# A decoder layer on one core: its first six projection blocks, taken 128 contraction channels at a time

## The chip, the cores and the metric

The kernel runs on one core of one Trainium2 chip. The metric is the device time of one execution in microseconds (us); lower is better. PE is the matrix engine (TensorE), DVE the vector engine, ACT the scalar engine, POOL the GpSimd engine, and SP the engine whose queue issues most transfers (DMAs).

## The reference, cut to what matters

One layer over 256 tokens of width 1024, all in fp32:

```
ada = silu(c) @ w_ada + b_ada              # (1, 6*1024)
sh1, sc1, gt1, sh2, sc2, gt2 = split(ada, 6)
h    = x * (1 + sc1) + sh1                 # 256 x 1024
proj = h @ w_in                            # split into qa ka va | hq hf hi hg | ga gb
ya, yb = attention(qa, ka, va), gated_recurrence(hq, hf, hi, hg)
mixed = sigmoid(ga) * (ya @ w_branch_a) + sigmoid(gb) * (yb @ w_branch_b)
x  = layer_norm(alpha * x + gt1 * (mixed @ w_out))
h2 = x * (1 + sc2) + sh2
y  = peer(h2)      # top-16 of 16384 experts per head: gelu(h2 . u_e), then a weighted sum of v_e
out = layer_norm(alpha * x + gt2 * y)
```

The first projection cannot start before `sh1` and `sc1` are known, and these need 2048 columns of `w_ada` (8 MB), summed over 1024 channels.

## The kernel before, in words

**Matmuls.** Every fp32 product is made of three passes of a rounded type: an operand is split into a high part (a copy into the rounded type, `split_hi`, on ACT) and a low part (raw minus high, `split_lo`, on DVE or POOL), and `three` issues high x high, low x high and high x low. A matmul here has a 128x128 stationary operand and 256 moving columns.

**Blocks.** The projections, branches, output projection and query projection are 34 blocks (`b` = 0 to 33) of 256 weight columns, each over all 1024 channels: 48 matmuls of 256 columns. HF, HQ and HI are blocks 0 to 5, the gate of the recurrence 6 and 7, then attention and gates to 21, the branches 22 to 25, the output projection 26 to 29 (WOUT), the query projection 30 to 33. A block's weights come as two pieces of 512 KB through a ring of four slots, `raw`, `w_hi`, `w_lo`. SP loads piece m when piece m-4 has its low part (`lo_ready`); ACT splits it when PE has used piece m-4 (`piece_used`); PE takes it after the low part. Blocks use two banks of PSUM in turn (natural ones a second pair too), and PE starts block b when the result of block b-2 has been taken by ACT or DVE.

**adaLN.** `w_ada` is taken as 48 tiles of 128 channels x 1024 columns through four slots. DVE adds each, times the channel's silu(c), onto a row of accumulators (`sum_ada`, L960). The first 16 tiles (the first third: sh1 and sc1) come ahead of everything. When they are summed, PE sums over the partitions with 16 one-column matmuls (L692), DVE makes h from x (L982), ACT and DVE split it (`a_hi`, `a_lo`), and PE starts block 0. The other 32 tiles are loaded and summed beside blocks 2 to 24, by the list in `ada_at`. Gate 1 and the second modulation are summed over the partitions ahead of and after block 26, gate 2 after block 27 (L800); gate 2 then goes by a DVE copy of one row and a POOL transfer to memory, and is read back, broadcast, near the end.

**After the blocks.** The U stage multiplies h2 with all expert rows `u` (128 pieces), DVE picks the top 16 and builds a gate matrix W beside it, and the V stage multiplies W with `v` (128 pieces of twelve 512-column matmuls, L905, ring of four as above, with W split by ACT and DVE, L1299). A residual and a layer norm end the kernel.

Each engine runs its instructions in the order of its program, written out by hand; a wait holds up everything behind it on that engine. The lines that the steps below touch most:

```python
for c in range(2 * KC):                                   # PE, L688 on
    if c % KC == 0:
        pe.wait_ge(ada_done, c + KC)
    last = nc.tensor.matmul(px[0][:, c:c + 1], acc[:, 0, c * P:(c + 1) * P], ones_col[:, :],
                            start=True, stop=True)
last.then_inc(mod1_ready, 1)
...
dve.wait_ge(hi_ready, m + 1)                              # DVE, split_lo
```

Of the kernel before, what the change touches and what calls it, by code (L numbers as in the profile page):

```python
# [5 lines left out]
P = 128  # L6
F32 = mybir.dt.float32
# [32 lines left out]
UP = 2 * NA  # L40
# [5 lines left out]
POOL_LO = range(4, 24)  # L46
# [3 lines left out]
ADA_TILES = 6 * D // ADA_W * KC  # L50
ADA_THIRD = ADA_TILES // 3


def ada_tile(t):

    third, r = divmod(t, ADA_THIRD)
    k, half = (r % KC, r // KC) if third == 0 else divmod(r, 2)
    return third, k, half
# [8 lines left out]
def ada_at(b):  # L67

    first = ADA_THIRD
    out = []  # L70
    for x in range(2, BRANCH + 3):
        n = 0 if x == 21 else 2 if x % 2 == 0 and x < 22 else 1
        if x == b:
            out = list(range(first, first + n))
        first += n
    assert first == ADA_TILES
    return out


def layer(nc, xT_d, x_d, c_d, w_ada_d, b_ada_d, ws_d, lb_d, norm_g_d, ln1_g_d, ln1_b_d, ln1_cols_d,  # L80
          keys_d, u_d, v_d, ln2_g_d, ln2_b_d, x1_d, gt2_d, out_d):
    with ExitStack() as ctx:
# [36 lines left out]
        mod1 = small("mod1", 2 * KC)  # L119
        mod2 = small("mod2", 2 * KC)  # L120
# [15 lines left out]
        ginv = small("ginv", TT * PH)  # L136

# [33 lines left out]
        gt2_row = sb("gt2_row", AR + 5120, [D])  # L171
# [47 lines left out]
        px = [bank("px0"), bank("px1"), bank("px2"), bank("px3")]  # L219

# [11 lines left out]
        small_landed, xT_landed, norm_landed = sem("small_landed"), sem("xT_landed"), sem("norm_landed")  # L232
        bias_landed = [sem(f"bias_landed{g}") for g in range(3)]
# [6 lines left out]
        mod1_ready, h_ready = sem("mod1_ready"), sem("h_ready")  # L240
# [11 lines left out]
        gt1_done, gt2_done, mod2_done, gt1_ready, gt2_ready = (sem(s) for s in (  # L252
            "gt1_done", "gt2_done", "mod2_done", "gt1_ready", "gt2_ready"))
# [6 lines left out]
        gt2_spilled, x1_spilled = sem("gt2_spilled"), sem("x1_spilled")  # L260
# [24 lines left out]
        def _(sp):  # L285
# [18 lines left out]
            def load_bias(g):
                sp.wait_ge(acc_cleared, g + 1)
                sp.dma_start(acc[0:1, g % 2], b_ada_d[0:1, g * 2 * ADA_W:(g + 1) * 2 * ADA_W]) \
                    .then_inc(bias_landed[g], 16)
# [3 lines left out]
            for t in range(2):  # L311
                load_ada(t)
            load_bias(0)
            for t in range(2, ADA_THIRD):
                load_ada(t)
            sp.dma_start(xT[:, :, :], xT_d.rearrange("(k p) t -> p k t", p=P)).then_inc(xT_landed, 16)
            load_block(0)
            load_block(1)
            load_bias(1)
            sp.dma_start(norm_g[:, :], norm_g_d.partition_broadcast(P)).then_inc(norm_landed, 16)  # L320
            for b in range(2, NA):
                load_block(b)
# [23 lines left out]
        def _(pool):  # L346
# [13 lines left out]
            for g in range(2):  # L360
                nc.gpsimd.memset(acc[:, g], 0.0).then_inc(acc_cleared, 1)
# [38 lines left out]
            pool.wait_ge(gt2_ready, 1)  # L400
            pool.dma_start(gt2_d, gt2_row[0:1, :]).then_inc(gt2_spilled, 16)
# [9 lines left out]
            pool.wait_ge(gt2_spilled, 16)  # L411
# [4 lines left out]
            pool.dma_start(gt2_b[:, :], gt2_d.rearrange("a n -> (a n)").partition_broadcast(P)).then_inc(end_landed, 16)  # L416
# [3 lines left out]
            pool.wait_ge(end_landed, 48)  # L420
# [7 lines left out]
        def _(act):  # L428
# [10 lines left out]
            def take_query(r):  # L439
                act.wait_ge(piece_used, 2 * (WQ + r) + 2)  # L440
# [4 lines left out]
            act.wait_ge(small_landed, 32)  # L445
            nc.scalar.activation(c_sig[:, :], c_col[:, :], ACT.Sigmoid).then_inc(c_sig_ready, 1)

            for b in range(NA):
                split_hi(2 * b)
                split_hi(2 * b + 1)  # L450
                if b == 0:
                    for half in range(2):
                        q = slice(half * KC // 2, (half + 1) * KC // 2)
                        act.wait_ge(h_ready, half + 1)
                        copy(a_hi[:, q], xT[:, q]).then_inc(act_hi, 1)
                e = b - 2
                if e >= 0:
                    s = e % 2
                    act.wait_ge(piece_used, 2 * e + 2)
                if HF <= e < HF + 2:  # L460
                    r = e - HF
                    nc.scalar.activation(lf[:, r * 512:(r + 1) * 512], pw[s][:, :], ACT.Sigmoid).then_inc(act_took, 1)
                if HQ <= e < HQ + 2:
                    r = e - HQ
                    nc.scalar.activation(qh[:, r * 512:(r + 1) * 512], pw[s][:, :], ACT.Sigmoid).then_inc(sig_done, 1)
                if HI <= e < HI + 2 or VA <= e < VA + 2:
                    dst, r = (vh, e - HI) if e < VA else (va, e - VA)
                    copy(dst[:, 0, r * 256:(r + 1) * 256], pw[s][:, 0:256])
                    copy(dst[:, 1, r * 256:(r + 1) * 256], pv[s][:, 0:256]).then_inc(act_took, 1)
                if HGATE <= e < HGATE + 2:  # L470
                    r = e - HGATE
                    for t, src in enumerate((pw[s], pv[s])):
                        last = nc.scalar.activation(sgh[:, t, r * 256:(r + 1) * 256], src[:, 0:256], ACT.Sigmoid)
                    last.then_inc(sig_done, 1)
# [172 lines left out]
        def _(pe):  # L647
# [29 lines left out]
            def rows_piece(b, h, x_hi, x_lo):  # L677

                hi, lo = (w.rearrange("p (k c) -> p k c", k=KC // 2) for w in weights(2 * b + h))
                for t, bk in enumerate((pw[b % 2], pv[b % 2])):  # L680
                    q = slice(t * P, (t + 1) * P)
                    last = three(bk[:, 0:256],
                                 [(x_hi[:, 4 * h + k, q], x_lo[:, 4 * h + k, q], hi[:, k], lo[:, k])
                                  for k in range(KC // 2)], start=h == 0, stop=h == 1)
                last.then_inc(piece_used, 1)


            pe.wait_ge(consts, 1)  # L688
            for c in range(2 * KC):
                if c % KC == 0:  # L690
                    pe.wait_ge(ada_done, c + KC)
                last = nc.tensor.matmul(px[0][:, c:c + 1], acc[:, 0, c * P:(c + 1) * P], ones_col[:, :],  # L692
                                        start=True, stop=True)
            last.then_inc(mod1_ready, 1)

            def after(b):
# [84 lines left out]
                if b == WOUT - 1:  # L781
                    pe.wait_ge(ada_done, ADA_TILES)
                    pe.wait_ge(pT_ready, HEADS)
                    for half in range(2):
                        last = nc.tensor.matmul(px[half][:, :], ones_pp[:, :], acc[:, 1, half * 512:(half + 1) * 512],
                                                start=True, stop=True)
                    last.then_inc(gt1_done, 1)
                if b == WOUT:
                    pe.wait_ge(ya_copied, HEADS // 2)
                    for c in range(KC):  # L790
                        nc.tensor.matmul(px[2][:, c:c + 1], acc[:, 1, ADA_W + c * P:ADA_W + (c + 1) * P],
                                         ones_col[:, :], start=True, stop=True)
                    for c in range(KC):
                        last = nc.tensor.matmul(px[2][:, KC + c:KC + c + 1], acc[:, 0, c * P:(c + 1) * P],
                                                ones_col[:, :], start=True, stop=True)
                    last.then_inc(mod2_done, 1)
                if b == WOUT + 1:
                    pe.wait_ge(gt1_ready, 1)
                    for half in range(2):
                        last = nc.tensor.matmul(px[half][0:1, :], ones_col[:, :],  # L800
                                                acc[:, 0, ADA_W + half * 512:ADA_W + (half + 1) * 512], start=True, stop=True)
                    last.then_inc(gt2_done, 1)

            for b in range(NA):
                for h in range(2):
                    m = 2 * b + h
                    pe.wait_ge(lo_ready, m + 1)
                    if h == 0 and b >= 2:
                        pe.wait_ge(dve_took if b - 2 in DVE_EVAC else act_took, evac_count(b - 2))
                    if b < BRANCH and b not in NATURAL:  # L810
                        columns_piece(m, pw[b % 2][:, h * T:(h + 1) * T], halves=0 if m == 0 else None)
# [5 lines left out]
                    elif b < WOUT:  # L817
                        if b == BRANCH and h == 0:
                            pe.wait_ge(act_lo, 4)
                        if b < BRANCH + 2 and h == 1:  # L820
                            pe.wait_ge(act_hi, 4)
                        columns_piece(m, (pw, pv)[h][b % 2], act_chunk=HG * h, chunks=HG, cols=2 * P)
                    else:
# [8 lines left out]
                        columns_piece(m, pw[b % 2][:, h * T:(h + 1) * T], halves=4 if m == 2 * WQ else None)  # L832
# [83 lines left out]
            for v in range(NK - RING):  # L916
# [3 lines left out]
                last.then_inc(piece_used, 1)  # L920
            for t in range(TT):
# [8 lines left out]
        def _(dve):  # L930
# [32 lines left out]
            dve.wait_ge(small_landed, 32)  # L963
# [449 lines left out]
```

## Time and profile before

| | |
|---|---|
| median of three runs | 1105.98 us (1104.92 to 1107.73) |
| profiled execution | 1107.95 us, its span 1106.2 us |
| PE busy | 1034.2 us, 93% of the span |
| DVE busy | 733.4 us |
| ACT busy | 495.1 us |
| POOL busy | 388.0 us |
| moved by DMA | 204.90 MB, mean 185 GB/s |

The span is the time from the first to the last instruction in the trace; the time of the execution has a little around it. Busy times are sums over the instructions of an engine; a matmul's duration includes its way through the array, so matmuls overlap, and their pace is read from start to start.

### The profile page before, as it was taken

The numbers are of one execution on the slowest core, as the hardware profiler recorded it, in microseconds if no ns is written. First come the engines' busy times: TensorE is split into PE (matmuls) and PEld (weight loads), VectorE is DVE, ScalarE is ACT, GpSimd is POOL, SyncE is SP. The second block draws the span as 40 slices with busy tenths as digits, with TensorE's granted clock in tenths as the row PEclk, the third lists the DMA queues.
The fourth block names the chain that finished last, engine by engine and source line by source line (L and its number), as shares of the span: only waits on it lengthen the run. The fifth ranks groups of instructions, "written<-read, shape, count | busy, mean of one in ns | idle before, by whom it ended". The sixth has DMA issues, their size and how long they took to land.

```text
span 1106.2 us, 18066 instructions
## 1 busy us (share of the span) xinstructions
PE 1034.2 (93%) x7078; PEld 960.9 (87%) x7078; DVE 733.4 (66%) x1548; ACT 495.1 (45%) x744; POOL 388.0 (35%) x181
## 2 busy tenths in 40 slices
PE   1499899798799999999999999999999999999995
PEld 1499898697799999999999999998888888888884
DVE  6687998786469805955666676776555665555556
ACT  1346454642344445454434334345444555444551
POOL 3023532200067877886666666630001000000002
PEclk9999999898799999999999999999999999999998
DMA  8789775554345555554444444436667765565660
GB/s 279 268 293 311 250 255 163 172 171 141 107 152 174 176 184 173 181 183 152 152 135 135 150 137 135 151 107 225 196 193 258 259 193 193 198 192 193 191 191 38
DMA packets 58186, 204.90 MB, mean 185 GB/s; under 512 B 6643, under 2 KB 8691, under 8 KB 58099
## 3 DMA queue, kind: packets, MB, share of 16 engines
q1 hardware_dynamic: 56806, 199.03, 54.8%
q0 software_dynamic: 1296, 4.72, 1.1%
q8 instruction: 56, 0.92, 0.3%
q14 instruction: 28, 0.23, 0.1%
HBM read 201.63 MB, written 2.10 MB: 184 GB/s over the span
## 4 chain that ended last, share of the span: by engine, by line
PE 88%; DVE 6%; DMA 2%; ACT 1%; issue 1%; POOL 1%; SPq 0%; DVEq 0%; ACTq 0%
PE px L905 31%; PE pw L651 15%; PE pw L652 15%; PE pw L653 15%; PE px L877 5%; DMA ada<-in_w_ada 2%; DVE acc L960 1%; PE pv L651 1%; PE pv L652 1%; PE pv L653 1%; DVE w_lo L948 1%; POOL w_lo L357 1%; PE px L843 1%; DMA acc<-in_b_ada 0%; DVE xT L982 0%
## 5 line engine op out<-in xcount | busy, mean ns | idle before, releaser
L430 ACT ACTIVATE w_hi<-raw 128x1024 fp32r<-128x1024 f32 x324 | 342.0, 1057 | 414.0 <-PE px L905 160.9
L357 POOL TENSOR_TENSOR w_lo<-raw,w_hi 128x1024 fp32r<-128x1024 f32 x148 | 363.8, 2459 | 262.1 <-ACT w_hi L430 180.0
L651 PE MATMUL pw<-a_hi,w_hi 128*128 128x256 f32 x1376 | 400.2, 291 | 18.6 <-DVE a_lo L991 12.6
L652 PE MATMUL pw<-a_lo,w_hi 128*128 128x256 f32 x1376 | 392.2, 285 | 0.0
L653 PE MATMUL pw<-a_hi,w_lo 128*128 128x256 f32 x1376 | 392.1, 285 | 0.0
L948 DVE TENSOR_TENSOR w_lo<-raw,w_hi 128x1024 fp32r<-128x1024 f32 x176 | 215.1, 1224 | 179.7 <-ACT w_hi L430 174.5
L651 PEld LDWEIGHTS pw<-a_hi,w_hi 128*128 128x128 f32 x1376 | 266.9, 194 | 21.2 <-issue 14.6
L652 PEld LDWEIGHTS pw<-a_lo,w_hi 128*128 128x128 f32 x1376 | 267.2, 194 | 0.1
L653 PEld LDWEIGHTS pw<-a_hi,w_lo 128*128 128x128 f32 x1376 | 266.7, 194 | 0.0
L905 PE MATMUL px<-w_lo,ws_hi 128*128 128x512 f32 x512 | 157.7, 389 | 0.0
L905 PE MATMUL px<-w_hi,ws_lo 128*128 128x512 f32 x512 | 157.6, 389 | 0.0
L905 PE MATMUL px<-w_hi,ws_hi 128*128 128x512 f32 x512 | 157.6, 389 | 0.0
L905 PEld LDWEIGHTS px<-w_hi,ws_lo 128*128 128x128 f32 x512 | 96.1, 188 | 20.0
L905 PEld LDWEIGHTS px<-w_lo,ws_hi 128*128 128x128 f32 x512 | 96.1, 188 | 19.9
L905 PEld LDWEIGHTS px<-w_hi,ws_hi 128*128 128x128 f32 x512 | 96.1, 188 | 19.8
L1291 DVE TENSOR_TENSOR W<-px,W 128x248 f32<-128x248 f32 (+31 forms) x64 | 34.9, 546 | 81.6 <-ACT W L430 81.4
L422 POOL TENSOR_TENSOR z<-z,ln_g 128x1024 f32<-128x1024 f32 x1 | 2.3, 2338 | 246.9 <-DVE z L1356 246.9
L1281 DVE TENSOR_SCALAR oh_i<-pv,idx 128x128 f32<-128x128 f32 x256 | 86.9, 401 | 0.0
L960 DVE SCALAR_TENSOR_TENSOR acc<-ada,sc_col,acc 128x1024 f32<-128x1024 f32 x48 | 71.2, 1500 | 7.8 <-DMA ada<-in_w_ada 5.2
L877 PE MATMUL px<-oh_j,oh_i 128*128 128x128 f32 x512 | 67.6, 275 | 0.0
L877 PEld LDWEIGHTS px<-oh_j,oh_i 128*128 128x128 f32 x512 | 62.8, 192 | 0.0
L1299 DVE TENSOR_TENSOR ws_lo<-W,ws_hi 128x256 fp32r<-128x256 f32 x128 | 53.3, 418 | 0.0
(288 smaller groups left out, 929.2 us busy)
## 6 DMA issues: line engine op xcount, KB each, us to landing
raw<-in_u SPq DMA_DIRECT2D x128, 512.0 KB, 3.6
raw<-in_v SPq DMA_DIRECT2D x128, 512.0 KB, 4.5
raw<-in_ws SPq DMA_DIRECT2D x68, 512.0 KB, 4.9
ada<-in_w_ada SPq DMA_DIRECT2D x48, 512.0 KB, 6.3
xT<-in_xT SPq DMA_DIRECT2D x1, 1024.0 KB, 9.0
x_nat<-in_x SPq DMA_DIRECT2D x1, 1024.0 KB, 4.9
x_spill<-x POOLq DMA_DIRECT2D x1, 1024.0 KB, 6.2
x_b<-x_spill POOLq DMA_DIRECT2D x1, 1024.0 KB, 7.3
```

The lines of the kernel that those rows point to most:

```text
L357: nc.gpsimd.tensor_tensor(w_lo[:, m % RING], raw[:, m % RING], w_hi[:, m % RING].bitcast(F32), ALU.subtract) \
L430: return nc.scalar.activation(out, in_, ACT.Copy, **kw)
L651: nc.tensor.matmul(out, lh, rh, start=start and x == 0, stop=False)
L652: nc.tensor.matmul(out, lh, rl, start=False, stop=False)
L653: last = nc.tensor.matmul(out, ll, rh, start=False, stop=stop and x == len(pairs) - 1)
L877: last = nc.tensor.matmul(px[n % 4][:, y * P:(y + 1) * P], oh_i[n % 2][:, y], oh_j[n % 2][:, y], start=True, stop=True)
L905: last = nc.tensor.matmul(px[2 * t + half][:, :], l[:, v % RING, q], r[:, half * 512:(half + 1) * 512], start=v == 0 and x == 0, stop=v == ...
L948: v.tensor_tensor(w_lo[:, m % RING], raw[:, m % RING], w_hi[:, m % RING].bitcast(F32), ALU.subtract).then_inc(lo_ready, 1)
L960: v.scalar_tensor_tensor(a, ada[:, t % ADA_SLOTS], sc_col[:, k:k + 1], a, ALU.mult, ALU.add).then_inc(ada_done, 1)
L1281: last = v.tensor_scalar(oh_i[k][:, y], iota_p, idx[:, 0, t + y:t + y + 1], idx[:, 2, t + y:t + y + 1], ALU.is_equal, ALU.mult)
L1291: v.tensor_tensor(w, px[n % 4][:, :].rearrange("p (t j) -> p j t", t=4)[:, 0:rows], w, ALU.mult) \
L1299: v.tensor_tensor(ws_lo[:, r % RING], W[:, r], ws_hi[:, r % RING].bitcast(F32), ALU.subtract).then_inc(wsplit_lo, 1)
```

## The change

- **Blocks 0 to 5** lose the ring. Their weights and the first third of `w_ada` are laid out by chunk: chunk c holds 128 contraction channels of all six blocks (128 x 1536 weights, 786 KB, three slots `raw1`) and the adaLN columns that give sh1 and sc1 for these 128 channels (1 MB, three slots `ada1`). Per chunk DVE sums the adaLN columns into two halves (`sum_part`, eight operations of 256 columns), PE sums them over the partitions (`mod1`, four one-column matmuls), ACT adds the bias and writes the high part of h and h itself, DVE the low part (`h_lo`), ACT and DVE split the chunk's weights (`split_hi1`, `split_lo1`, two slots), and PE issues the 36 matmuls of the chunk into six PSUM banks. The adaLN sum for chunk c+1 stands on PE behind the fourth block of chunk c.
- Their results are taken by ACT after the loads of blocks 6 and 7 are split.
- The tiles of `w_ada` beside the blocks become 24, from block 6 on (two at every third block).
- **Gate 2** leaves the output projection and the spill to memory. Its eight tiles are loaded and summed by DVE at every fourth piece of V from piece 70 and 72 on, PE sums them over the partitions after piece 112 with four 512-column fp32 matmuls, and DVE adds them to the bias row, which is broadcast by DMA.
- Natural blocks use the two halves of one bank instead of two banks, and are taken with one instruction.

```diff
-UP = 2 * NA
+FIRST = 6
+UP = 2 * (NA - FIRST)
...
-        n = 0 if x == 21 else 2 if x % 2 == 0 and x < 22 else 1
+    for x in range(FIRST, BRANCH + 3):
+        n = 0 if x == 21 else 1 if x % 3 else 2
...
+p1 = [pw[1], pv[0], pv[1], px[1], px[2], px[3]]
...
 # SP
+def load_ada1(c):
+    s = c % CHUNK_SLOTS
+    if c >= CHUNK_SLOTS:
+        sp.wait_ge(part_ready, c - CHUNK_SLOTS + 1)
+    if c < KC - 1:
+        sp.dma_start(ada1[s][:, :, :], ada1_d[c]).then_inc(ada1_landed[s], 16)
+    else:
+        sp.dma_start(ada1[s][:, 0:4], ada1_d[c][:, 0:4]).then_inc(ada1_landed[s], 16)
+        sp.dma_start(ada1[s][:, 4:8], ada1_d[c][:, 4:8]).then_inc(ada1_end_landed, 16)
+def load_raw1(c):
+    s = c % CHUNK_SLOTS
+    if c >= CHUNK_SLOTS:
+        sp.wait_ge(lo1_ready, c - CHUNK_SLOTS + 1)
+    sp.dma_start(raw1[s][:, :], w1_d[c]).then_inc(raw1_landed[s], 16)
...
-for t in range(2):
+load_ada1(0)
+load_x(0)
+load_raw1(0)
+load_raw1(1)
+load_ada1(1)
+load_x(1)
+load_raw1(2)
+load_ada1(2)
+load_x(2)
+for c in range(3, KC):
+    load_raw1(c)
+    load_ada1(c)
+load_block(FIRST)
+load_block(FIRST + 1)
...
 for m in range(UP, VP + NK):
     load_piece(m)
+    r = m - VP
+    if GT2_LOAD <= r < GT2_LOAD + 4 * KC and (r - GT2_LOAD) % 4 == 0:
+        k = (r - GT2_LOAD) // 4
+        if k == 0:
+            sp.wait_ge(piece_used, VP + GT2_ROW)
+        if k >= 2:
+            sp.wait_ge(gt2_summed, k - 1)
+        sp.dma_start(ada2[k % 2][:, :], w_ada_d[k * P:(k + 1) * P, 3 * D:4 * D]).then_inc(ada2_landed[k % 2], 16)
...
 # POOL
-pool.wait_ge(gt2_ready, 1)
-pool.dma_start(gt2_d, gt2_row[0:1, :]).then_inc(gt2_spilled, 16)
...
 # ACT
+def split_hi1(c):
+    act.wait_ge(raw1_landed[c % CHUNK_SLOTS], 16 * (c // CHUNK_SLOTS + 1))
+    if c >= 2:
+        act.wait_ge(chunk_used, c - 1)
+    copy(hi1[c % 2][:, :], raw1[c % CHUNK_SLOTS][:, :]).then_inc(hi1_ready, 1)
+split_hi1(0)
+act.wait_ge(b_cols_ready, 1)
+for c in range(KC):
+    if c + 1 < KC:
+        split_hi1(c + 1)
+    act.wait_ge(x_chunk_landed[0 if c == 0 else 1 if c < 4 else 2], 16)
+    act.wait_ge(mod1_done, c + 1)
+    for s in range(2 * c, 2 * c + 2):
+        last = nc.scalar.activation(mod1[:, s:s + 1], px[0][:, s:s + 1], ACT.Identity, bias=b_cols[:, s:s + 1])
+    last.then_inc(mod1_copied, 1)
+    act.wait_ge(mod1_copied, c + 1)
+    for out in (a_hi, xT):
+        last = nc.scalar.activation(out[:, c], xT[:, c], ACT.Identity, scale=mod1[:, 2 * c + 1:2 * c + 2],
+                                    bias=mod1[:, 2 * c:2 * c + 1])
+    last.then_inc(h_hi_ready, 1)
+split_block(FIRST)
+split_block(FIRST + 1)
+for e in range(FIRST):
+    src = acc_bank(e)
+    act.wait_ge(first_done, e + 1)
...
 # PE
+def mod1(c):
+    pe.wait_ge(part_ready, c + 1)
+    for s in range(2):
+        for i in range(2):
+            last = nc.tensor.matmul(px[0][:, 2 * c + s:2 * c + s + 1], part[c % 2][:, i, s * P:(s + 1) * P],
+                                    ones_col[:, :], start=i == 0, stop=i == 1)
+    last.then_inc(mod1_done, 1)
+mod1(0)
+for c in range(KC):
+    pe.wait_ge(lo1_ready, c + 1)
+    pe.wait_ge(h_lo_ready, c + 1)
+    for b in range(FIRST):
+        last = first_block(b, c)
+        if b == 3 and c + 1 < KC:
+            mod1(c + 1)
+    if c < KC - 1:
+        last.then_inc(chunk_used, 1)
...
-                if b == WOUT + 1:
-                    pe.wait_ge(gt1_ready, 1)
-                    for half in range(2):
-                        last = nc.tensor.matmul(px[half][0:1, :], ones_col[:, :],
...
+                if v == GT2_ADD:
+                    pe.wait_ge(gt2_summed, KC)
+                    for half in range(2):
+                        for s in range(2):
+                            last = nc.tensor.matmul(pw[half][:, :], ones_pp[:, :], gt2_acc[s][:, half * 512:(half + 1) * 512],
...
 # DVE
+def split_lo1(c):
+    dve.wait_ge(hi1_ready, c + 1)
+    if c >= 2:
+        dve.wait_ge(chunk_used, c - 1)
+    v.tensor_tensor(lo1[c % 2][:, :], raw1[c % CHUNK_SLOTS][:, :], hi1[c % 2][:, :].bitcast(F32), ALU.subtract) \
+        .then_inc(lo1_ready, 1)
+def sum_part(c):
+    s = c % CHUNK_SLOTS
+    dve.wait_ge(ada1_landed[s], 16 * (c // CHUNK_SLOTS + 1))
+    if c >= 2:
+        dve.wait_ge(mod1_done, c - 1)
+    for k in range(KC):
...
+def h_lo(c):
+    dve.wait_ge(h_hi_ready, c + 1)
+    v.tensor_tensor(a_lo[:, c], xT[:, c], a_hi[:, c].bitcast(F32), ALU.subtract).then_inc(h_lo_ready, 1)
+sum_part(0)
+split_lo1(0)
+for c in range(KC):
+    if c + 1 < KC:
+        split_lo1(c + 1)
+    h_lo(c)
+    if c + 1 < KC:
+        sum_part(c + 1)
...
-                    if r == 2:
-                        dve.wait_ge(gt2_done, 1)
-                        for half in range(2):
-                            ins = v.tensor_copy(gt2_row[0:1, half * 512:(half + 1) * 512], px[half][0:1, :])
...
+                if r == GT2_ADD + 4:
+                    dve.wait_ge(gt2_done, 1)
+                    dve.wait_ge(gt2_bias_landed, 16)
+                    for half in range(2):
+                        q = slice(half * 512, (half + 1) * 512)
+                        ins = v.tensor_tensor(gt2_b[:, q], pw[half][:, :], gt2_b[:, q], ALU.add)
```

## Rows read from the trace of the kernel before

**Rows 1.** The chain that ended last, by engine, from the page.
```profile
PE 88%; DVE 6%; DMA 2%; ACT 1%; issue 1%; POOL 1%; SPq 0%; DVEq 0%; ACTq 0%
```
**Rows 2.** Windows: stretch, length, busy of PE, PEld, DVE, ACT, POOL, clock, DMA share, GB/s.
```profile
0.00:36.70 36.70, 6.44 (x30) 6.38 (x30) 21.93 (x23) 3.08 (x5) 9.15 (x20) 1.00 0.86 299
106.00:131.00 25.00, 22.15 (x178) 21.34 (x177) 22.67 (x17) 15.25 (x19) 11.12 (x3) 1.00 0.72 243
820.00:1060.00 240.00, 240.00 (x1060) 198.81 (x1059) 142.19 (x181) 120.64 (x178) 3.40 (x6) 1.00 0.63 209
```
**Rows 3.** Timeline of the start: start, duration, engine, line, operation.
```profile
1.72 0.90 SPq L301 DMA_DIRECT2D ada<-in_w_ada  x2
...
33.81 3.58 PE L692 MATMUL px<-ones_col,acc 128*128 128x1 f32 x16 [10.32 <-DVE acc L960]
45.45 0.55 PE L651 MATMUL pw<-a_hi,w_hi 128*128 128x256 f32 x1 [8.07 <-DVE a_lo L991]
...
82.26 0.28 PE L651 MATMUL pw<-w_hi,a_hi 128*128 128x256 f32 x1
```
**Rows 4.** Windows of PE alone over blocks 0 to 5: busy, clock, DMA share, GB/s.
```profile
45.40:82.20 36.80, 36.75 (x288) 1.00 0.87 298
45.40:50.30 4.90, 4.85 (x23) 1.00 0.78 237
```
**Rows 5.** Timeline of ACT and DVE: operations of the sizes nearest to the new ones.
```profile
50.85 1.06 ACT L430 ACTIVATE w_hi<-raw 128x1024 fp32r<-128x1024 f32 x1 [6.09 <-PE pw L653]
51.95 1.23 DVE L948 TENSOR_TENSOR w_lo<-raw,w_hi 128x1024 fp32r<-128x1024 f32 x1 [3.23 <-ACT w_hi L430]
54.69 0.58 ACT L462 ACTIVATE lf<-pw 128x512 f32<-128x512 f32 x1
83.67 0.37 ACT L430 ACTIVATE vh<-pw 128x256 f32<-128x256 f32 x1
212.14 1.91 ACT L549 ACTIVATE sig_a<-sig_a 128x2048 f32<-128x2048 f32 x1
223.24 0.69 DVE L1115 TENSOR_TENSOR mix<-br_a,br_b 128x512 f32<-128x512 f32 x1
248.28 0.42 DVE L1131 TENSOR_TENSOR x<-pw,gt 128x256 f32<-128x256 f32 x1
249.06 0.76 DVE L1134 SCALAR_TENSOR_TENSOR x<-x_nat,x 128x256 f32<-128x256 f32 x2
```
**Rows 6.** The chain that ended last, 236 to 262 us: start, duration, what.
```profile
238.49 1.72 PE px L785 x4
245.95 1.68 PE px L791 x16
...
258.34 1.81 PE px L800 x4
```
**Rows 7.** Windows of PE around pauses: busy, granted clock, DMA share, GB/s.
```profile
203.20:205.20 2.00, 0.03 (x2) 1.00 0.82 242
213.00:214.00 1.00, 0.71 (x3) 0.50 1.08 386
217.00:218.00 1.00, 1.00 (x8) 0.67 0.00 0
248.00:249.00 1.00, 1.00 (x8) 0.69 0.54 217
271.00:272.00 1.00, 0.84 (x8) 1.00 0.45 184
275.00:276.00 1.00, 0.00 (x0) 0.85 0.87 320
```
**Rows 8.** DVE's adaLN multiply-adds, a group of the page: busy, mean ns.
```profile
L960 DVE SCALAR_TENSOR_TENSOR acc<-ada,sc_col,acc 128x1024 f32<-128x1024 f32 x48 | 71.2, 1500 | 7.8 <-DMA ada<-in_w_ada 5.2
```
**Rows 9.** Timeline of PE between 106 and 131 us: two of its pauses, in brackets.
```profile
112.02 0.39 PE L651 MATMUL pw<-a_hi,w_hi 128*128 128x256 f32 x1 [0.80 <-DVE w_lo L948]
...
129.25 0.39 PE L651 MATMUL pw<-w_hi,a_hi 128*128 128x256 f32 x1 [1.36 <-POOL w_lo L357]
```

More of the change, by code:

```diff
@@ L39 @@
 RING = 4
-UP = 2 * NA
+FIRST = 6
+FW = 256 * FIRST
+UP = 2 * (NA - FIRST)
 VP = UP + NK
@@ L45, with used @@
 ENDS_AFTER = (18, GA_U - 2)
-POOL_LO = range(4, 24)
+POOL_LO = range(FIRST, 24)
 ADA_W, ADA_SLOTS = 1024, 4
-ADA_TILES = 6 * D // ADA_W * KC
-ADA_THIRD = ADA_TILES // 3
+ADA_TILES = 3 * KC
+CHUNK_SLOTS = 3
+GT2_ROW, GT2_LOAD, GT2_SUM, GT2_ADD = 60, 70, 72, 112
 def ada_tile(t):
-    third, r = divmod(t, ADA_THIRD)
-    k, half = (r % KC, r // KC) if third == 0 else divmod(r, 2)
-    return third, k, half
+    half, k = (t % 2, t // 2) if t < 2 * KC else (2, t - 2 * KC)
+    return half // 2, k, half
+def used(b, h=1):
+    return 2 * (b - FIRST) + h + 1
 def evac_count(b):
@@ L470, in _ @@
+            for b in range(FIRST + 2, NA):
+                split_block(b)
+                e = b - 2
+                s = e % 2
+                act.wait_ge(piece_used, used(e))
+                if VA <= e < VA + 2:
+                    r = e - VA
+                    copy(va[:, :, r * 256:(r + 1) * 256], pw[s][:, :].rearrange("p (a n) -> p a n", a=TT)).then_inc(act_took, 1)
                 if HGATE <= e < HGATE + 2:
                     r = e - HGATE
-                    for t, src in enumerate((pw[s], pv[s])):
-                        last = nc.scalar.activation(sgh[:, t, r * 256:(r + 1) * 256], src[:, 0:256], ACT.Sigmoid)
@@ L683, in rows_piece @@
                                  [(x_hi[:, 4 * h + k, q], x_lo[:, 4 * h + k, q], hi[:, k], lo[:, k])
-                                  for k in range(KC // 2)], start=h == 0, stop=h == 1)
+                                  for k in range(KC // 2)], start=h == 0 and t == 0, stop=h == 1 and t == 1)
                 last.then_inc(piece_used, 1)
-            pe.wait_ge(consts, 1)
[L689 to L693, printed above, removed]
@@ L694, in _, with first_block @@
-            last.then_inc(mod1_ready, 1)
+            def mod1(c):
[5 more added lines that the diff above has]
+                last.then_inc(mod1_done, 1)
+            def first_block(b, c):
+                hi, lo = (w[c % 2][:, 256 * b:256 * (b + 1)] for w in (hi1, lo1))
+                for s in range(2):
+                    q = slice(s * P, (s + 1) * P)
+                    pair = (a_hi[:, c, q], a_lo[:, c, q], hi, lo) if b in NATURAL else (hi[:, q], lo[:, q], a_hi[:, c], a_lo[:, c])
+                    last = three(p1[b][:, s * T:(s + 1) * T], [pair], start=c == 0 and s == 0, stop=c == KC - 1 and s == 1)
+                if c == KC - 1:
+                    last.then_inc(first_done, 1)
+                return last
```

264 lines of the change are left out of this document (139 added, 125 removed).

## The prediction

> **What bounds the kernel now.** I read the chain of work that ended last first: 88% of it is PE [rows 1], so what counts is when PE starts and where it pauses. The table of windows [rows 2] shows where: until 36.7 us PE has 6.4 us of work while the transfers run at 299 GB/s, from 106 to 131 us it loses 2.85 us, and in the V stage (820 to 1060) it is busy throughout, with DVE at 142 of 240 us. So a microsecond of PE work added in V costs a microsecond, and DVE work added there costs nothing while it stays under PE.
>
> The PE rows of the start [rows 3] give the stage that is rebuilt: the one-column matmuls that sum adaLN's first third end at 37.4, the first projection matmul starts at 45.45, and the first one of block 6 at 82.26. Between these stand the 288 matmuls of 6 blocks [rows 4]. The first 23 took 4.85 us (0.213 each from start to start), the other 265 took 31.9 (0.12 each): the first five microseconds ran at half rate, 1.2 instead of 2.4 GHz. In these windows the granted clock reads 1.00 all the same, so here I go by the pace.
>
> Everything else is counted from one mark, the first matmul of block 6: 82.3 now.
>
> **The new first stage.** Durations of sizes that do not occur are interpolated in [rows 5]. ACT: 512 columns 0.58, 1024 1.06, 2048 1.91, so 1536 columns 1.49. DVE: 512 columns 0.69, 1024 1.23, so 1536 columns 1.77; 256 columns 0.42; two 256-column multiply-adds 0.76, so the eight of one `sum_part` some 3 us. A handover from ACT to DVE took 0.04 (51.91 to 51.95); with two to and from PE I put 0.2 for all.
>
> Start: chunk 0 is released late because DVE's order is `split_lo1(0)`, `split_lo1(1)`, `h_lo(0)`, so the weights of chunk 1 must land first. Up to there 2.75 MB are queued (by the shapes 1.05 for ada1, 0.13 for x, twice 0.79 for weights). The first large load was issued at 1.72 [rows 3]; with a microsecond until bytes flow, an estimate, and 0.299 MB/us they are in at about 12; then 1.49 + 1.77 + 0.42 + 0.2 gives a first matmul at 15.8. That is the gain: 29.6 us earlier than 45.45.
>
> Then the pauses. In iteration c, ACT issues `split_hi1(c+1)` ahead of h(c), and DVE `split_lo1(c+1)` ahead of `h_lo(c)`; both wait for `chunk_used` of c, the end of chunk c-1, since hi1 and lo1 have two slots. Queued behind these waits on ACT and DVE stands h(c), without which PE cannot start chunk c. So from chunk 1 to chunk 6 PE stands still while the weights of the chunk after next are split: 1.49 + 1.77 + 0.42 + 0.2 = 3.9 us, six times, 23.3 us in all. ACT's h(c), two tiny and two 256-column activations (0.37 for one such row, about 1 us in all), runs beside the 1.77 and adds nothing. Chunk 7 has no such split; its h ends about 0.4 us after chunk 6.
>
> PE's work in a chunk is 36 matmuls and a mod1 of four one-column matmuls. Eight of these took 1.68 us at the full clock and 3.58 at half [rows 3, 6], so one mod1 is 0.84 or 1.8. `sum_part(c+1)` (3 us) runs under the 24 matmuls ahead of mod1 (2.9 at 0.12) and hardly shows.
>
> What the clock does decides the size. The granted clock [rows 7] stayed at 1.00 over a pause of 2 us (203.2 to 205.2). It fell 3.9 us after the last dense matmul at 271.8 (275 to 276 reads 0.85) and 2.4 us after dense work gave way to one-column matmuls (245.95; 248 to 249 reads 0.69, though PE counts as busy). It came back 4.4 us after dense work began at 213.3 (217 to 218 reads 0.67). A chunk offers the worst of both: 0.84 of one-column work, 1.4 dense, 3.9 idle. Nothing in the trace shows a pause between 2 and 3.9 alone. I take the value of the nearer row, 3.9: the clock is lost about once a chunk and comes back after some 5 us, so the first 24 matmuls of a chunk run at 0.213.
>
> The Trainium skill (TensorE: Matmul & The Clock Gate, "HAM oscillation — how this bites in real kernels") tells of a loop whose bursts of matmuls are separated by waits and which therefore begins every K tile at the half clock, and advises keeping the K loop contiguous. By that rule the sum is the one below that ends at 96; by the 2 us row alone it would be the one that ends at 83. This case has shown neither yet for such a loop.
>
> Sum with every chunk started at half clock: 24 x 0.213 + 0.84 + 12 x 0.12 + 0.16 drain = 7.55; with its pause 11.45. Six of these from 15.8 give 84.5; chunk 6 without pause but with the late h, 7.8, gives 92.3; chunk 7 36 x 0.12 = 4.3 gives 96.6. Block 6 starts 14.3 us later than now. Bounds: if only chunk 0 starts cold, a chunk is 5.32 + 3.9 = 9.2 and block 6 starts at 15.8 + 11.45 + 5 x 9.2 + 5.6 + 4.3 = 83.2 (+0.9). If in half of the chunks the clock comes back only after mod1, each of those costs 2.1 more (1.8 for 0.84, and 12 matmuls at 0.213): 103 (+21).
>
> **The rest.**
> - Loads of blocks 6 and 7 are queued behind chunk 7's and land under chunks 5 to 7; the six first evacuations (0.58 each on ACT) lie beside blocks 6 and 7, 11.5 us of PE. Nothing, or if that cover fails 2 to 3 us on DVE, which now multiplies out two blocks and shapes f just then.
> - adaLN tiles beside the blocks: 24 instead of 32, and one instead of two at block 10, where DVE's multiply-adds (1.5 us each in the mean [rows 8]) stand ahead of the split that PE waited 0.80 us for at 112.02 [rows 9]. I take -0.8. The pause of 1.36 at 129.25 sits behind block 12, which keeps two tiles. Bounds: 0 to -2.85, all that PE lost there.
> - Gate 2 leaves the output projection: two matmuls, 1.81 us at 258.34 [rows 6], inside a dense stretch of PE: -1.8. The row copy on DVE and POOL's spill go too; the next thing there waits for PE's last block, so they give nothing more.
> - Gate 2 in V: four 512-column fp32 matmuls. Two of that form took 1.72 us [rows 6], so +3.4, paid in full, as PE is the bound. Eight DVE multiply-adds of 1.5, one every fourth piece, lie in DVE's 98 idle us; uncovered they would cost 12. DVE waits for the four matmuls once (3.4 us), behind which the split of piece 117 stands, but that cannot start before PE has used 113. Eight loads of 0.5 MB go onto SP's queue at a DMA share of 0.63; the waits ahead of them are met before SP comes there, so nothing.
> - One evacuation instead of two for the natural blocks, the bias columns, POOL's later clearing of acc (memsets, before blocks begin): nothing, beside PE's matmuls.
>
> Sum: 14.3 - 0.8 - 1.8 + 3.4 = +15.1 us. The profiled execution had 1107.95 us (span 1106.2 and 1.75 around it), which gives 1123.1; against the median of 1105.98 it was 2 us high, so I give 1121.
>
> **Rivals.**
> 1. *Warm loop*: 3.9 us with dense work right ahead is short enough and the clock stays. The 2 us row speaks for it, the 275.7 and 248.4 falls against it. +0.9 - 0.8 - 1.8 + 3.4 = +1.7: about 1108, no change by the bound of 0.3% (3.3 us), which is about what separates a change from none here.
> 2. *Faster, transfers bound*: the splits of c+1 do not hold up chunk c, and chunks follow the loads. It decides if h(c) reaches PE before chunk c-1 ends. 15.7 MB at 0.299 MB/us end at 55; four multiply-adds, mod1, h and chunk 7 add 8: block 6 at 63, -19, about 1088. The order of the statements speaks against it: h(c) is queued behind the waits on both engines.
> 3. *Clock back late*: as in the upper bound, +21, or with the evacuations uncovered +24: 1128 to 1131. The one-column matmuls in the middle of each chunk speak for it; the quick return at 217.7 against.
> 4. *The sums in V uncovered*: another +12 at most; DVE's idle time speaks against it.
>
> **How the numbers follow.** Forecast (cold start in most chunks) 0.70, warm loop 0.14, transfers bound 0.06, clock late 0.09, V uncovered 0.01. The forecast's own range is 1114 to 1127. The 80% range takes in the warm loop with the best of its bounds and the late clock: 1105 to 1131. Slower by over 0.3%: 0.70 + 0.09 + 0.01 and a few of the warm cases, 0.82. Within: the rest of the warm ones, 0.11. Faster: 0.07.
>
> **What would show it.** PE's first projection matmul near 16; six pauses of 3.9 us, each ended by DVE's `a_lo`, with a 1536-column ACT copy and a 1536-column DVE subtraction inside; a granted clock that swings between 0.5 and 1; block 6 near 96; no stall between blocks 6 and 9; four fp32 matmuls, 3.4 us, in V. The prediction is wrong if chunks follow each other at about 6 us, or if the clock holds.

## The result and the profile after

The changed kernel takes 1121.48 us (median of 4 runs, 1121.00 to 1122.01) against 1105.88 for the kernel before in 4 runs beside it: a ratio of 1.0141, 95% interval 1.0126 to 1.0155. It is slower, by 15.6 us; the prediction was 1121. The profiled execution has 1121.86 us and a span of 1120.1.

First the chain of work that ended last, by engine, of the changed kernel:

```profile
PE 89%; DVE 5%; ACT 2%; DMA 1%; issue 1%; POOL 1%; SPq 0%; ACTq 0%; DVEq 0%
```

PE sets the end as before [rows 1]. The windows of all engines (length; busy PE, PEld, DVE, ACT, POOL; clock, DMA share, GB/s) show the early start and the V stage:

```profile
0.00:36.70 36.70, 16.92 (x96) 16.51 (x96) 18.24 (x37) 11.24 (x16) 8.64 (x20) 0.95 0.87 328
820.00:1060.00 240.00, 240.00 (x1060) 198.74 (x1059) 150.63 (x189) 120.18 (x177) 3.42 (x6) 1.00 0.69 227
```

In the first 36.7 us PE now does 16.9 us of work where it did 6.4 [rows 2]. In V it is busy throughout in both kernels, and DVE's 8.4 us more fit under it. The timeline of PE has the two marks, the first projection matmul and the first of block 6 (start, duration, operation; in brackets the idle time ahead of it and what ended that):

```profile
16.76 0.55 PE L734 MATMUL pw<-a_hi,hi 128*128 128x256 f32 x1 [2.24 <-DVE a_lo L1101]
...
95.52 0.28 PE L734 MATMUL pw<-w_hi,a_hi 128*128 128x256 f32 x1
```

Against 45.45 and 82.26 [rows 3]: the first matmul is 28.7 us earlier and block 6 is 13.3 us later. Between the marks lie the eight chunks. Windows of PE alone, each from the first matmul of one chunk to that of the next (length, busy, clock, DMA share, GB/s):

```profile
16.76:28.77 12.01, 8.16 (x45) 1.00 1.02 411
28.77:39.55 10.78, 6.93 (x45) 0.84 0.54 179
39.55:50.32 10.77, 6.92 (x44) 0.84 0.47 170
50.32:61.05 10.73, 6.88 (x44) 0.82 0.80 271
61.05:71.57 10.52, 6.67 (x45) 0.82 0.69 276
71.57:83.49 11.92, 8.07 (x44) 0.75 0.00 0
83.49:91.13 7.64, 6.93 (x45) 0.78 0.00 1
91.13:95.50 4.37, 4.37 (x36) 1.00 0.35 101
```

Length less busy is the pause: 3.85 us six times, 0.71 ahead of chunk 7. The loads are not what holds the chunks: in the longest but the first, 71.57 to 83.49, nothing is transferred. The waits between 16 and 96 us (total, times, longest) name who holds whom, and the timeline of all engines shows one pause from end to end:

```profile
ACT hi L489 <- PE px L736: 49.0, 6, 9.0
...
PE pw L734 <- DVE a_lo L1101: 26.1, 8, 3.9
```

```profile
57.30 1.48 ACT L489 ACTIVATE hi<-raw 128x1536 fp32r<-128x1536 f32 x1 [7.82 <-PE px L736]
...
58.81 1.76 DVE L1076 TENSOR_TENSOR lo<-raw,hi 128x1536 fp32r<-128x1536 f32 x1 [5.74 <-ACT hi L489]
59.12 0.60 ACT L526 ACTIVATE a_hi<-xT,mod 128x256 fp32r<-128x256 f32 x1
59.62 0.59 ACT L526 ACTIVATE xT<-xT,mod 128x256 f32<-128x256 f32 x1
60.49 0.42 DVE L1101 TENSOR_TENSOR a_lo<-xT,a_hi 128x256 fp32r<-128x256 f32 x1
...
61.05 0.55 PE L734 MATMUL pw<-a_hi,hi 128*128 128x256 f32 x1 [3.85 <-DVE a_lo L1101]
```

(`a_hi` and `xT` are ACT's h(c).) Read from the bottom: PE waits for `a_lo`, which stands on DVE behind the 1536-column `lo`, which needs ACT's `hi`, which waited 7.82 us for PE's last matmul of the chunk before. The weights split here belong to the chunk after the one that PE is waiting to start. What the pause does to the clock is seen in one-microsecond windows of PE:

```profile
59.00:60.00 1.00, 0.00 (x0) 1.00 0.85 287
60.00:61.00 1.00, 0.00 (x0) 0.72 0.99 406
...
62.00:63.00 1.00, 1.00 (x7) 0.50 1.02 418
63.00:64.00 1.00, 1.00 (x7) 0.57 1.03 422
64.00:65.00 1.00, 1.00 (x11) 1.00 1.03 422
```

PE's clock falls to half (0.50, the level of 1.2 GHz) in the pause, and the next chunk runs at it until 63 to 64. All six chunks behind a 3.85 us pause show it, with a mean granted clock of 0.75 to 0.84.

Later parts, on PE's timeline: the two pauses that stood at 112.02 and 129.25 before [rows 9], the matmuls behind the last softmax of the attention (`prob`), the first matmul of the branches, and the first one behind the query projection.

```profile
125.11 0.39 PE L734 MATMUL pw<-a_hi,w_hi 128*128 128x256 f32 x1 [0.64 <-DVE w_lo L1057]
...
141.24 0.39 PE L734 MATMUL pw<-w_hi,a_hi 128*128 128x256 f32 x1 [0.27 <-POOL w_lo L420]
...
217.26 0.77 PE L863 MATMUL px<-ident,prob 128*128 128x128 f32 x3 [1.97 <-DVE prob L1217]
...
226.11 0.55 PE L734 MATMUL pw<-a_hi,w_hi 128*128 128x256 f32 x1 [4.11 <-DVE a_lo L1236]
...
322.93 0.60 PE L945 MATMUL px<-keys,qpT 128*128 128x256 f32 x2
```

And gate 2 in V, in the chain that ended last (start, duration, what; the four fp32 matmuls are recorded as eight):

```profile
1063.40 3.44 PE pw L1027 x8
```

The four pauses that lay between 106 and 131 us before, now between 124 and 142, sum to 1.61 us where they had 2.85. The same branch matmul stood at 213.29 before (+12.8), the same `keys` matmul at 312.50 (+10.4), and DVE's first step behind V (gate 2 times the result), 1102.34 now, at 1088.43 (+13.9).

### The profile page after: what moved, and what is told of

The parts are those of the page before. It is cut to its first block, busy times and chain, and to the rows that moved or that the text cites. A ratio compares the mean times of both kernels' runs of the same rounds, so it can differ in the third digit from the quotient of the medians.

```text
span 1120.1 us, 18177 instructions
## 1 busy us (share of the span) xinstructions
PE 1049.8 (94%) x7114; PEld 974.6 (87%) x7114; DVE 733.3 (65%) x1585; ACT 502.8 (45%) x764; POOL 378.4 (34%) x177
## 4 chain that ended last, share of the span: by engine, by line
PE 89%; DVE 5%; ACT 2%; DMA 1%; issue 1%; POOL 1%; SPq 0%; ACTq 0%; DVEq 0%
PE px L1007 31%; PE pw L734 15%; PE pw L735 15%; PE pw L736 15%; PE px L979 5%; PE pv L735 1%; PE pv L736 1%; PE pv L734 1%; ACT hi L489 1%; DVE lo L1076 1%; PE px L776 1%; PE px L945 1%; POOL w_lo L420 1%; PE px L734 1%; DVE w_lo L1057 1%
## 5 line engine op out<-in xcount | busy, mean ns | idle before, releaser
L489 ACT ACTIVATE w_hi<-raw 128x1024 fp32r<-128x1024 f32 x312 | 329.0, 1057 | 358.0 <-PE px L1007 170.0
L420 POOL TENSOR_TENSOR w_lo<-raw,w_hi 128x1024 fp32r<-128x1024 f32 x146 | 357.0, 2446 | 309.4 <-DVE w_lo L1057 162.1
L734 PE MATMUL pw<-a_hi,w_hi 128*128 128x256 f32 x1312 | 381.0, 290 | 9.6 <-DVE a_lo L1130 4.5
L735 PE MATMUL pw<-a_lo,w_hi 128*128 128x256 f32 x1312 | 373.0, 284 | 0.0
L736 PE MATMUL pw<-a_hi,w_lo 128*128 128x256 f32 x1312 | 373.0, 284 | 0.0
L1057 DVE TENSOR_TENSOR w_lo<-raw,w_hi 128x1024 fp32r<-128x1024 f32 x166 | 203.1, 1225 | 164.0 <-ACT w_hi L489 161.0
L734 PEld LDWEIGHTS pw<-a_hi,w_hi 128*128 128x128 f32 x1312 | 253.5, 193 | 11.9 <-issue 5.7
L735 PEld LDWEIGHTS pw<-a_lo,w_hi 128*128 128x128 f32 x1312 | 253.8, 193 | 0.1
L736 PEld LDWEIGHTS pw<-a_hi,w_lo 128*128 128x128 f32 x1312 | 253.4, 193 | 0.0
L489 ACT ACTIVATE ws_hi<-W 128x256 fp32r<-128x256 f32 x128 | 50.9, 400 | 0.7 <-DVE W L1420 0.7
```

What stands on the lines that cost most here:

```text
L420: nc.gpsimd.tensor_tensor(w_lo[:, m % RING], raw[:, m % RING], w_hi[:, m % RING].bitcast(F32), ALU.subtract) \
L489: return nc.scalar.activation(out, in_, ACT.Copy, **kw)
L734: nc.tensor.matmul(out, lh, rh, start=start and x == 0, stop=False)
L735: nc.tensor.matmul(out, lh, rl, start=False, stop=False)
L736: last = nc.tensor.matmul(out, ll, rh, start=False, stop=stop and x == len(pairs) - 1)
L1057: v.tensor_tensor(w_lo[:, m % RING], raw[:, m % RING], w_hi[:, m % RING].bitcast(F32), ALU.subtract).then_inc(lo_ready, 1)
```

## The experiments

Theories of the chunk loop. **Order**: the splits of c+1, queued ahead of h(c), make the six pauses, and the pauses cost the clock. **Loads**: the chunks follow the transfers. **Clock first**: PE's slow matmuls, not the pauses themselves, carry the delay. The times below are medians, with the ratio to the kernel before and its 95% interval; "block 6" is its first matmul, the mark that stands at 82.26 before and at 95.52 after the change.

**e1_order: the splits of c+1 behind h(c), on both engines.** Nothing else changes.

```diff
 # ACT, for c in range(KC):
-    if c + 1 < KC:
-        split_hi1(c + 1)
     ... mod1 and h(c) ...
     last.then_inc(h_hi_ready, 1)
+    if c + 1 < KC:
+        split_hi1(c + 1)
 # DVE, for c in range(KC):
-    if c + 1 < KC:
-        split_lo1(c + 1)
     h_lo(c)
     if c + 1 < KC:
         sum_part(c + 1)
+        split_lo1(c + 1)
```

> Only the order of statements changes: ACT makes h(c) ahead of the high split of chunk c+1, and DVE makes the low part of h(c), then the sums of chunk c+1, then the low split of chunk c+1. Theory (PE stands still because h is queued behind the splits that wait for the chunk before): the six pauses of 3.85 us shrink to below 1 us, which is the way from mod1 over ACT's h (1.5 us) and DVE's low part (0.42 us) to PE; a chunk takes about 6.2 us at full clock, block 6 starts near 67 instead of 95.5, and the time is about 1093 (1091 to 1098). Rival (the loads bound the loop): chunks no faster than 6.5 us, with ACT waiting for the weights, and 1098 or more. Rival (the one-column matmuls alone let the clock fall): pauses gone, but the granted clock still swings, a chunk takes about 8 us, block 6 near 80, time about 1106.

Measured: 1092.66 us, 0.9878 (0.9861 to 0.9894), 28.8 us under the change and 12.9 under the kernel before (1105.60 in the runs beside it). Block 6 starts at 66.07. A chunk's window, the wait of PE between 16 and 67, and the end of a pause on the timeline:

```profile
43.27:49.40 6.13, 5.43 (x44) 1.00 0.96 336
```

```profile
PE pw L734 <- DVE a_lo L1101: 7.2, 8, 2.3
```

```profile
48.80 1.49 ACT L489 ACTIVATE hi<-raw 128x1536 fp32r<-128x1536 f32 x1
48.83 0.43 DVE L1101 TENSOR_TENSOR a_lo<-xT,a_hi 128x256 fp32r<-128x256 f32 x1 [1.13 <-ACT xT L524]
...
49.40 0.36 PE L734 MATMUL pw<-a_hi,hi 128*128 128x256 f32 x1 [0.71 <-DVE a_lo L1101]
```

ACT's copy now runs beside `a_lo` and not ahead of it; 0.70 us of pause stays, the clock reads 1.00, and a chunk takes 6.1 us instead of 10.5 to 11.9. The same loads, in the same order, feed it. That rules out the loads.

**e3_slots: a third slot for hi1 and lo1, the order left as the change has it.** The other way to free the wait.

```diff
-hi1 = [sb(f"hi1_{s}", AR + 3072 + FW * s, [FW], F32R) for s in range(2)]
+hi1 = [..., sb("hi1_2", 4096, [FW], F32R)]      # lo1 likewise, at 8192
-if c >= 2:
-    act.wait_ge(chunk_used, c - 1)
-copy(hi1[c % 2][:, :], ...)
+if c >= 3:
+    act.wait_ge(chunk_used, c - 2)
+copy(hi1[c % 3][:, :], ...)                     # DVE and PE likewise
```

> The order stays as in the changed kernel, but the split weights of the chunks have three slots instead of two (the third lies in the ring of blocks 6 and 7, not in use yet), so the splits of chunk c+1 wait for chunk c-2. Theory (the wait for a slot, with h behind it, makes the pause): like the new order, pauses below 1 us, block 6 near 67, about 1093 (1091 to 1098). Rival (the pause is the work of ACT and DVE itself, which does not fit beside a chunk): pauses stay above 2 us and the time above 1105.

Measured: 1092.4 us, 0.9881 (0.9863 to 0.9899), block 6 at 66.31, pauses of 0.70. With the queues in the change's order the loss is gone as well. So it takes both, the order and the full slots; either alone is harmless.

**e5_act_only, e6_dve_only: e1's edit on ACT alone, on DVE alone** (one run each).

> Only ACT's order changes: h(c) ahead of the high split of chunk c+1; DVE still makes the low split of chunk c+1 ahead of the low part of h(c). Theory (either engine's wait alone holds h up): the pauses stay at 3.85 us, since DVE's low split still waits for ACT's high split, which waits for the chunk before; 1121 (1118 to 1124). Rival (ACT's order is what counts): pauses below 1.5 us and about 1095.

> Only DVE's order changes: low part of h(c), then the sums of chunk c+1, then the low split of chunk c+1; ACT still makes the high split of chunk c+1 ahead of h(c). Theory: the pause is then ACT's high split, ACT's h and DVE's low part of h, 1.48 + 1.5 + 0.42 + 0.2 = 3.6 us, so nearly nothing is won; 1119.5 (1116 to 1123). Rival (DVE's order is what counts): pauses below 1.5 us and about 1095.

Measured: 1120.54 and 1118.37 us. PE's waits for `a_lo`, 16 to 98 us of e5_act_only and 16 to 93 us of e6_dve_only:

```profile
PE pw L734 <- DVE a_lo L1101: 29.1, 8, 5.3
```

```profile
PE pw L734 <- DVE a_lo L1101: 24.6, 8, 3.6
```

The six pauses between chunks are 3.85 us in e5_act_only, as in the change, and 3.61 in e6_dve_only; the 5.3 is the wait ahead of the first matmul, which came at 19.82 there. Block 6 starts at 97.64 and 92.62. h(c) passes through both engines, so it must stand ahead of the split on both; mending one queue gives back 3 of the 29 us at most, by one run each.

**e2_warm, e7_warm26: the pauses filled with matmuls.** 16, or 26, matmuls behind each of chunks 0 to 5 write into a bank that nothing reads; the output is unaffected. They were to part the clock's share of the loss from the pause's.

```diff
+if c < KC - 2:
+    for _ in range(16):                          # 26 in e7_warm26
+        nc.tensor.matmul(pw[0][:, 0:T], a_hi[:, 0, 0:P], a_hi[:, 0], start=True, stop=True)
```

> After each of chunks 0 to 5 PE runs 16 more matmuls of 256 columns into a bank that nothing reads, inside the pause (1.9 us at full clock, 3.4 at half, so the 3.85 us pause is never lengthened). Theory (half of the loss is the clock, which falls in the pauses): the pauses stay, the granted clock stays at 1.00 from chunk 1 on, chunks 1 to 6 take 5.3 us of PE each instead of 6.7 to 8.1, and the time falls by about 9 us to 1112 (1110 to 1115). Rival (the matmuls of this loop are slow for another reason, such as the six banks or the order of operands): no change, 1121.

> As with 16 extra matmuls after each of chunks 0 to 5, but 26: 3.1 us at full clock, so 0.7 us of the pause is left. With 16 the clock still fell in four of the six chunks after the first, with 1.94 us left. Theory (the clock falls because PE has nothing dense to do for part of the pause, and a rest as short as the 0.7 us of the reordered kernel does not lower it): the clock holds from chunk 1 on, chunks 1 to 6 take 5.2 to 5.4 us of PE, and the time is 1111.5 (1109 to 1114). Rival (mod1's one-column matmuls lower it whatever fills the pause): the clock still falls in some chunks; then the extra matmuls at half clock outlast the pause, and the time is 1117 or more.

Measured: e2_warm 1117.56 us, 1.0093 (1.0071 to 1.0114), block 6 at 91.49, a miss. Its filler, the start of the next chunk on the timeline, and windows of PE:

```profile
55.37 2.08 PE L804 MATMUL pw<-a_hi 128*128 128x256 f32 x16
...
59.40 0.35 PE L734 MATMUL pw<-a_hi,hi 128*128 128x256 f32 x1 [1.94 <-DVE a_lo L1104]
```

```profile
58.00:59.00 1.00, 0.00 (x0) 1.00 0.87 274
59.00:60.00 1.00, 0.60 (x5) 0.97 0.94 377
60.00:61.00 1.00, 1.00 (x7) 0.50 1.04 385
```

The 1.94 us of idle time that were left were enough for the clock to fall, in four of the six chunks, behind a pause no longer than the one at 203.2 that left it at full in the kernel before [rows 7]; the last section returns to that one.

e7_warm26: 1111.01 us (10 runs), 1.0040 (1.0025 to 1.0056), block 6 at 85.72. Windows of PE:

```profile
56.00:57.00 1.00, 0.37 (x3) 1.00 0.91 209
...
60.00:61.00 1.00, 1.00 (x10) 1.00 1.03 422
```

With 0.74 us of idle time left the clock holds in every chunk, while h(c) comes as late as in the change. That splits the loss: from e1_order to e7_warm26, the late h(c) at full clock, block 6 moves by 19.7 us (85.72 less 66.07; six pauses longer by 3.15 make 18.9 of it, and chunk 0, which took 12.01 us instead of 8.07, 0.8 more than its pause); from e7_warm26 to the change, the clock, by 9.8 (95.52 less 85.72). The windows after agree: PE's busy time in chunks 1 to 6 exceeds e1_order's 5.43 by 1.50, 1.49, 1.45, 1.24, 2.64 and 1.50, in all 9.8. Two thirds of the loss is the pause itself; clock first is out as the main cause.

**e4_two: two matmuls instead of four for gate 2 in V**, the two accumulators being added on DVE beforehand.

```diff
-for s in range(2):
-    last = nc.tensor.matmul(pw[half][:, :], ones_pp[:, :], gt2_acc[s][...], start=s == 0, stop=s == 1)
+last = nc.tensor.matmul(pw[half][:, :], ones_pp[:, :], gt2_acc[0][...], start=True, stop=True)
...
+if r == GT2_ADD - 4:
+    v.tensor_tensor(gt2_acc[0][:, :], gt2_acc[0][:, :], gt2_acc[1][:, :], ALU.add)
```

> DVE adds the two halves of gate 2's sum after the last multiply-add (one more 1024-column addition, 1.2 us), and PE sums over the partitions with two 512-column matmuls instead of four. Theory (PE's work in V is paid in full, DVE's there costs nothing): 1.7 us less, 1119.8. Rival (these matmuls are hidden or the DVE work shows): no change or slower, 1121.5 or more.

Measured: 1119.27 us, 1.0111 (1.0088 to 1.0134). The interval overlaps the change's, so the time alone does not show it; the chain does:

```profile
1063.16 1.72 PE pw L1026 x4
```

1.72 us in place of 3.44, and PE still busy for all of 820 to 1060. From the `keys` matmul to DVE's first step behind V it is 777.65 us (322.70 to 1100.35 on e4_two's timeline) where the change has 779.41: 1.76 less. So matmuls in V are paid one for one, and DVE's extra add is free.

**e8_ahead: everything that the traces pointed to.** e1's order; `sum_part` a chunk further ahead; mod1 behind the second block and not the fourth; adaLN's loads ahead of the weights'; POOL's clearing of acc behind the first low split; e4's two matmuls.

```diff
 # SP: load_ada1(1) ahead of load_raw1(1), in the loop too
+pool.wait_ge(lo1_ready, 1)                      # ahead of the clearing of acc
-if b == 3 and c + 1 < KC:                       # PE: mod1 of c+1
+if b == 1 and c + 1 < KC:
 # DVE: sum_part(0), split_lo1(0), h_lo(0), sum_part(1), split_lo1(1), then for c in range(1, KC):
+    if c == 1:
+        sum_part(2)
     h_lo(c)
+    if c + 2 < KC:
+        sum_part(c + 2)
     if c + 1 < KC:
+        split_lo1(c + 1)
```

> A version meant to beat both: ACT makes h(c) ahead of the high split of chunk c+1; DVE makes the adaLN sums one chunk further ahead (low part of h(c), sums of c+2, low split of c+1), PE takes the sums of chunk c+1 behind the second block of chunk c instead of the fourth, the adaLN chunks are loaded ahead of the weights, POOL clears its accumulators only after the first low split, and gate 2 is summed with two matmuls. Expected: first matmul near 14.8, chunks of 5.2 to 5.4 us without pauses, block 6 near 60, and about 1084 (1081 to 1088). Rival (DVE, with 5.2 us of work a chunk, or the loads, at 1.97 MB a chunk, become the bound): chunks of 6 us, block 6 near 65, about 1089.

Measured: 1086.11 us, 0.9812 (0.9794 to 0.9829): 35 us under the change, 1.9% under the kernel before, the best version found. Window of all engines, and a wait of PE between 16 and 63:

```profile
14.00:60.00 46.00, 43.41 (x326) 43.15 (x327) 39.60 (x74) 24.58 (x40) 3.96 (x3) 1.00 0.89 340
```

```profile
PE px L777 <- DVE part L1093: 1.7, 1, 1.7
```

PE is busy for 43.4 of 46 us. Block 6 starts at 62.17, not at the 60 that I expected: PE waits once, 1.7 us, for a `sum_part`, which the moved clearing now slows (2.39 us instead of 0.62, last section).

## Why the prediction was right

The mechanism held, and the case that was given 0.70 came; several terms were off, and part of the agreement is their cancelling.

- *First matmul at 15.8*: 16.76. The step named the weights of chunk 1 as the late input. They came as forecast (ACT started on them at 11.86, against about 12), but they did not set the start. The chain that ended last goes over `sum_part(0)`, mod1 and ACT's h:

```profile
10.17 2.38 DVE part L1093 x6
...
12.68 1.85 PE px L776 x8
...
15.67 0.50 ACT xT L526
...
16.19 0.43 DVE a_lo L1101
```

  `sum_part(0)` took from 7.71 to 12.55, 4.8 us and not 3 (last section), and mod1 1.85, about what the prediction has for one at half clock; this path had not been followed. The two low splits, the path that had been, were through at 15.87, 0.3 us ahead of h. That the start came within a microsecond of 15.8 is in part luck.
- *Six pauses of 3.9 us*: six of 3.85, made of the 1.48, 1.76 and 0.42 that the interpolation had given, ended by `a_lo`. e1_order and e3_slots show the cause, by taking away the order or the full slots. They also show that rival 2, chunks that follow each other at about 6 us, is what this stage does once the queue is mended.
- *Clock lost about once a chunk, busy 7.55 each*: lost in all six, and chunks 1 to 6 were busy for 42.4 us instead of 45.3. What was mis-sized is the length at half rate: the clock came back sooner than after the 24 matmuls that I had assumed, and 9.8 us were lost to it where 6 x 24 x (0.213 - 0.12) gives 13.4. The Trainium skill's rule on bursts that are separated by waits (TensorE: Matmul & The Clock Gate, "HAM oscillation — how this bites in real kernels") would have ended the stage at 96; the trace agrees with it, at 95.5. The warm loop, rival 1, fell: the pauses did cost the clock, and e7_warm26 shows what the loop takes when it stays warm, 1111.
- *Block 6 at 96.6*: 95.5. The stage from the first matmul on took 78.7 us instead of 80.8, which makes up for the later start.
- *Pauses between 106 and 131, -0.8*: -1.24, but not where the term had it. The pause of 0.80 that was to go is still 0.64, and the one of 1.36, which was to stay, is 0.27; why that one shrank was not tried. And 0.8 of it, which the prediction had not looked at, was given back ahead of the branches: behind the pause of 1.97 us at 217.26 the clock fell, where the same pause had left it at full before [rows 7]. The matmuls from there to the next pause took 4.75 us instead of 3.16, and that pause was 0.84 shorter. Block 6 to the branches: +13.26 to +12.82.
- *Gate 2 out of the output projection, -1.8*: from the branches to the end of the query projection -2.4 in all; where the other 0.6 comes from was not tried.
- *Gate 2 in V, +3.4*: 3.44 in the chain; the sums on DVE (0.75 us for the first two, 1.28 for the others, where I took 1.5) made PE wait nowhere, so rival 4 fell.

In sum 13.26 - 0.44 - 2.39 + 3.48 = +13.9 between the profiled executions, against 14.3 - 0.8 - 1.8 + 3.4 = +15.1 as worked out. Between the medians it is +15.6; the prediction lowered its sum by 2 us because the profiled execution of before lay that much over its median, while that of after lies only 0.4 over its own. That the sum then met the median to within a microsecond was luck.

## What to carry to other kernels

In a hand-ordered queue, put work for the step after next behind the work that the next step needs, on every engine that the latter passes through: a wait for a slot of a double buffer, set ahead of it, makes the two buffers work like one. Here that turned a gain of 13 us into a loss of 16, and moving two statements (or a third slot) undid it. Look for it in the waits: the engine that ends PE's pause was itself waiting for PE's last matmul.

## What the runs showed of the hardware unexpectedly

- *An idle time of 2 us costs the clock in some executions and not in others.* In e2_warm 1.94 us were followed by half clock in four of six chunks; 0.70 to 0.74 us (e1_order, e7_warm26) never were, and 3.85 us (the change) always. The 2 us at 203.2 that left it at full [rows 7], the row that spoke for rival 1, are no safe case either. All ten traces have this pause, 1.96 to 1.98 us ahead of the same matmuls, and behind it the clock fell in six (the change, e1_order, e2_warm, e3_slots, e5_act_only, e8_ahead) and stayed in four (the kernel before, e4_two, e6_dve_only, e7_warm26). The change and e4_two run the same code up to there. A PE window behind the pause in the change (at 217.26, shown above), then the pause in e4_two's timeline, then the same window there:

```profile
218.00:219.00 1.00, 1.00 (x4) 0.50 0.55 180
```

```profile
217.50 0.55 PE L863 MATMUL px<-ident,prob 128*128 128x128 f32 x3 [1.96 <-DVE prob L1216]
```

```profile
218.00:219.00 1.00, 1.00 (x7) 1.00 0.79 152
```

  So one row in which a pause left the clock alone does not say that the next such pause will. The length of the pause does not decide it here, nor does the code ahead of it; what does, no run settles.
- *POOL's memset slows DVE.* Two rows of the timeline of the changed kernel, and the same DVE work in e8_ahead, first with the memsets moved away and then beside them:

```profile
6.31 3.71 POOL L444 MEMSET acc<- 128x2048 f32 x2
...
7.71 2.46 DVE L1090 TENSOR_SCALAR part<-ada,sc_col 128x256 f32<-128x256 f32 x2 [1.32 <-DMA ada<-in_ada]
```

```profile
7.67 0.62 DVE L1090 TENSOR_SCALAR part<-ada,sc_col 128x256 f32<-128x256 f32 x2 [1.29 <-DMA ada<-in_ada]
...
14.68 2.39 DVE L1090 TENSOR_SCALAR part<-ada,sc_col 128x256 f32<-128x256 f32 x2
```

  2.46 and 2.39 us against 0.62. In both slow cases the DVE pair ends 0.15 us behind POOL's memsets: 6.31 + 3.71 = 10.02 and 10.17 here, 16.91 (13.22 + 3.69 on e8_ahead's timeline) and 17.07 there. In e1_order the pair began 0.33 us earlier, at 7.38, and ended at the same 10.17. So it waits for them and does not merely share. The Trainium skill (SBUF — State Buffer, "SBUF: two separate sides") has GpSimd and some VectorE operations take a shared port pair as an exclusive lock, the later one waiting for the whole instruction of the other; the trace agrees in these three places. The clearing, which the prediction had put down as nothing, thus made `sum_part(0)`, which is on the chain to the first matmul, 1.8 us longer. In e8_ahead, without it there, that matmul came at 14.90, in e1_order, with it, at 16.78. What it would give in the change's own order, where the low splits end only 0.3 us ahead of h, was not tried.
- *The transfers ran faster than before.* 411 GB/s over chunk 0 against 299 in the first 36.7 us of before [rows 2], a stretch in which nearly nothing moves for the first 2.5 us (from 8 us on it is 321); the changed kernel's loads are of other shapes and wait for other slots, and which of these does it was not tried.
